# A decoder trunk's first mixer as one stage: projections, attention and output stage ordered together

## The edit

The first two stages go into the planner as one. While tile t's attention steps run, tile t+1's projections and tile t-1's output stage (now in pieces of 256 tokens) stand between them, and the planner picks the order on each engine and the PSUM bank of each product. Keys of all tiles stay in SBUF. Values go to HBM and come back through a ring of 10 buffers; the input weight (12 blocks of 256 columns) and the output stage's weights go to HBM once in bfloat16 and are re-read for every tile or piece through rings of 4 and 3 buffers. A value block holds 64 values, 64 ones, 64 values, so that one 128-wide product gives values and denominators of one head. The running sums over older tiles are rescaled by one factor per query block before a tile's own keys come in. Reciprocals of denominators are taken as exp(-ln x) on ScalarE. Weights of the first feed-forward network are loaded as parts of the mixer's memory come free. The stages behind it compute as before.

```diff
-def attention_order():
-
-    steps = [(t, c, b) for t in range(NTILE) for c in range(4) for b in range(4 * t + 4)]
-    out = [('bias', 0), ('aug', 0, 0), ('aug', 0, 1), ('aug', 0, 2), ('aug', 0, 3)]
-    out += [('qt', 0, c) for c in range(4)] + [('cv', 0), ('x', 0)]
-    places, n0 = {}, 0
-    for g, (t, c, b) in enumerate(steps):
-        if c == 0 and b == 0:
-            n0 = g
-            pieces = fill_of(t - 1) if t > 0 else []
-            if t == 7:
...
+NV, NW, NP, NSTG = 10, 4, 3, 3
...
+def windows_of():
+
+    at, out = 22.0, []
+    for t in range(NTILE):
+        pe = 13.6 * (t + 1) + 2 + (46 if t < 7 else 0) + (27 if t == 0 else 0) + (40.5 if t > 0 else 0) + (30 if t in (2, 3) else 0)
+        act = 20.6 * (t + 1) + 14 + (22 if t > 0 else 0)
+        d = max(pe, act) * 1.06
+        out.append((at, d))
+        at += d
+    return out, at
...
+def pre_jobs(o, t, at, span):
...
+            dep = uses_of(*old) + ([('wb', old[1])] if old[0] == 0 else []) if old else []
+            a = at + step * (i - 3)
+            if t == 0:
+                o.add('POOL', ('wl', t, blk), 1.0, -60 + i, dep, mb=1.05)
+                o.add('SP', ('wb', blk), 0.3, -20 + i, [('wl', t, blk)], mb=0.52)
+            else:
+                o.add('SP', ('wl', t, blk), 0.3, a, dep + [('wb', blk)], mb=0.52)
+    for i, p in enumerate(('k', 'v')):
...
+            o.add('PE', ('A' + p, t, s), PE_US(16, 256), a, [('xe', t, s), ('wl', wt, p.upper() + '0'), ('wl', wt, p.upper() + '1')], banks=[('A' + p, t, s)])
+            old = before_in(STAGED, STAGED_AT, (p, t, s), NSTG)
+            free = [('so',) + old, ('sc' + old[0],) + old[1:]] if old else []
+            o.add('DVE' if p == 'k' else 'ACT', ('A' + p + 's', t, s), DVE_US(512), a, [('A' + p, t, s)] + free, frees=[('A' + p, t, s)])
+            o.add('SP', ('so', p, t, s), 0.3, a, [('A' + p + 's', t, s)], mb=0.26)
+            if p == 'k':
+                kold = [('AkT', t, s // 2 - 1)] if s >= 2 else [('AkT', t - 1, 1)] if not z and t > 0 else []
+                o.add('POOL', ('sck', t, s), 0.7, a, [('Aks', t, s)] + kold)
+            elif z:
+                o.add('POOL', ('scv', t, s), 0.7, a, [('Avs', t, s)])
+            else:
+                vold = [('Avo', t, s - 2)] if s >= 2 else [('Avo', t - 1, s + 2)] if t > 0 else []
+                o.add('POOL', ('scv', t, s), 0.7, a, [('Avs', t, s)] + vold)
+                o.add('SP', ('Avo', t, s), 0.3, a, [('scv', t, s)], mb=0.2)
...
+def attention_jobs(o, t):
+
+    at, span = WIN[t]
+    nsteps = 16 * (t + 1)
+    for c in range(4):
+        for j in range(t + 1):
+            old = before_in(V_SEQ, V_AT, (t, c, j), NV)
+            a = at + span * (c * (4 * t + 4) + 4 * j) / nsteps
+            o.add('SP', ('vl', t, c, j), 0.3, a - 12, [('Avo', j, s) for s in range(4)] + ([('PV', STEP_AT[old[0], old[1], 4 * old[2] + 3])] if old else []), mb=0.2)
+        for b in range(4 * t + 4):
+            g = STEP_AT[t, c, b]
+            a = at + span * (g - STEP_AT[t, 0, 0]) / nsteps
+            own = b >= 4 * t
+            q = 512 - max(0, b - 4 * t) * 128
+            us = q / 2400 + (max(0, q - 128) / 2400 if own else 0) + 0.02
+            o.add('PE', ('S', g), us, a, [('Aqe', t, c), ('Ake', b // 4, 1)] + ([('Aau', t)] if own else []) + ([('E', g - 2, 1)] if g >= 2 else []),
+                  banks=[('s', g, 0), ('s', g, 1)])
+            for e in range(2):
+                o.add('ACT', ('E', g, e), q / 1200 + 0.22, a + 0.1, [('S', g), ('Abi', t)] + ([('PV', g - 4)] if g >= 4 else []), frees=[('s', g, e)], table='exp')
+            if own:
+                o.add('DVE', ('M', g), 0.37, a + 0.2, [('E', g, 0), ('E', g, 1)])
+            dep = [('M', g)] if own else [('E', g, 0), ('E', g, 1)]
+            if b == 4 * t and t > 0:
+                dep.append(('sc', t, c))
+            if b > 0:
+                dep.append(('PV', g - 1))
+            o.add('PE', ('PV', g), 2 * q / 2400 + 0.01, a + 0.3, dep + [('vl', t, c, b // 4)], banks=[('o', t, c, 0), ('o', t, c, 1)] if b == 0 else [])
+            if b == 4 * t - 1:
+                o.add('DVE', ('sc', t, c), 2 * DVE_US(512), a + 0.3, [('PV', g), ('Afx', t)])
+        g = last_step(t, c)
+        a = at + span * (g + 1 - STEP_AT[t, 0, 0]) / nsteps
+        older = [('at',) + ((t, c - 1) if c > 0 else (t - 1, 3))] if t + c > 0 else []
+        o.add('ACT', ('dl', t, c), 2 * ACT_US(512), a, [('PV', g)] + older, table='exp')
+        o.add('ACT', ('dr', t, c), ACT_US(512), a, [('dl', t, c)], table='exp')
+        slot = [('ao', t, c - 2)] if c >= 2 else [('ao', t - 1, c + 2)] if t > 0 else []
+        o.add('DVE', ('at', t, c), 2 * DVE_US(512), a, [('dr', t, c)] + slot, frees=[('o', t, c, 0), ('o', t, c, 1)])
+        o.add('SP', ('ao', t, c), 0.3, a, [('at', t, c)], mb=0.13)
...
+def post_jobs(o, p, at, span):
...
+        o.add('SP', ('pw', p, k), 0.3, at + u * (-6 + (2.2 * k if k < 4 else 24 + 2 * (k - 4) if k < 6 else 30 + 3 * (k - 6))), dep + [('pwst', kx) for kx in range(8)], mb=0.52)
+    norm = lambda k, m: ('P%d' % k, p)
+    for m in range(4):
+        a = at + 2.2 * u * m
+        o.add('PE', ('pwo', p, m), PE_US(16, n), a, cat + [('pw', p, m)], banks=[('pr', p, 0, m)])
+        post_residual(o, p, 0, m, a, w2, i)
+    post_norm(o, p, 0, at + 10 * u, n, i)
...
+        older = [('pox', p, 0)] if hp else [('pox', prev, 1)] if prev is not None else []
+        o.add('ACT', ('pdl', p, hp), ACT_US(w2), a, [('pom', p, hp)] + older, frees=[('pd', p, hp)], table='exp')
+        o.add('ACT', ('pdr', p, hp), ACT_US(w2), a, [('pdl', p, hp)], table='exp')
+        o.add('DVE', ('pox', p, hp), DVE_US(w2), a, [('pdr', p, hp)] + ([('pmo', prev, 3)] if prev is not None else [('mE',)]), frees=[('po', p, hp)])
+    for m in range(4):
+        a = at + u * (44 + 1.4 * m)
+        o.add('PE', ('pmo', p, m), PE_US(8, n), a, [('pox', p, 0), ('pox', p, 1), ('pw', p, 6 + m // 2)], banks=[('pr', p, 1, m)])
+        post_residual(o, p, 1, m, a, w2, i)
...
+def plan_mixer(o):
...
+        o.add('POOL', ('pwst', k), 1.2, WIN[0][0] - 8 + 2 * k, [], mb=2.0)
+    pre_jobs(o, 0, 0.0, 22.0)
+    memory_jobs(o, WIN[0][0] + 12)
+    for t in range(1, NTILE):
+        at, span = WIN[t - 1]
+        pre_jobs(o, t, at, span * 0.92)
+        if t == 2:
+            pre_jobs(o, 'S', at, span * 0.92)
+    for t in range(NTILE):
+        attention_jobs(o, t)
+    at, span = WIN[2]
+    sample_jobs(o, at + 4, span * 0.85)
+    for p in PIECES:
+        if p == 'S':
+            at, span = WIN[3]
+            post_jobs(o, p, at + 0.05 * span, 60)
+            continue
+        t = p // 2
+        if t < 7:
+            at, span = WIN[t + 1]
+            post_jobs(o, p, at + span * (0.12 + 0.45 * (p % 2)), max(60.0, 0.5 * span))
+        else:
+            post_jobs(o, p, ATT_END + 6 + 16 * (p % 2), 40)
+
...
+    plan_mixer(o)
+    last = len(STEPS) - 1
+    done = [('Ab', 7, 3), ('Ag', 7, 3), ('Ah', 7, 3), ('Acb', 7, 3), ('Aco', 7, 2), ('Aco', 7, 3), ('Acum', 7), ('Acy', 7), ('Alo', 7), ('Acs', 7), ('Aqe', 7, 3), ('Ake', 7, 1)]
+    done += [('so', p, 7, s) for p in 'kv' for s in range(4)] + [('Avo', 7, s) for s in range(4)] + [('Abi', 7), ('scat', 7)]
+    o.add('POOL', ('prE',), 0.1, WIN[6][0], done)
+    o.add('POOL', ('aE',), 0.1, ATT_END - 200, [('PV', last), ('S', last), ('at', 7, 3), ('ao', 7, 2), ('ao', 7, 3), ('sc', 7, 3), ('Aau', 7), ('Afx', 7), ('prE',)])
+    o.add('POOL', ('pE',), 0.1, ATT_END - 200, [('psp', 14), ('psp', 15), ('pnrm', 15, 1, 1), ('pmo', 15, 3), ('pT', 15, 1, 1)])
+    g_free = lambda j: [('aE',)] if j < 6 else [('prE',)]
+    ffn_weight_jobs(o, 0, ATT_END - 60, g_free, lambda b: [('prE',)] if b == 0 else [('pE',)])
+    f0 = ATT_END + 8
+    ffn_jobs(o, 'F0', f0, 86)
+    gmlp_jobs(o, f0 + 950, 54)
...
-                    for e_ in range(2):
-                        mm(PS[4][64 * e_:64 * e_ + 64, qlo:512], lhsT=Vs[:, b, c * 128 + 64 * e_:c * 128 + 64 * e_ + 64], rhs=Pb[g % 4][:, e_, qlo:512], start=first, stop=end)
-                    for e_ in range(2):
-                        last = mm(PS[5][64 * e_:64 * e_ + 64, qlo:512], lhsT=ones_b[:, 0:64], rhs=Pb[g % 4][:, e_, qlo:512], start=first, stop=end)
...
+                    for e in range(2):
+                        po = take(('o', t, c, e), ('dve', ('at', t, c)), ('act', ('dl', t, c))) if b == 0 else PS[PLACE['o', t, c, e]]
+                        last = mm(po[:, qlo:512], lhsT=VR[slot][:, b % 4, 64 * e:64 * e + 128], rhs=Pb[g % 4][:, e, qlo:512],
+                                  start=(b == 0), stop=(b in (4 * t - 1, 4 * t + 3)), skip_group_check=(own and t > 0))
+                    last.then_inc(*pe.done(it))
...
+                    run(out=Rc[0:64, :], in_=bank(('o', t, c, 0))[64:128, :], func=AF.Ln)
+                    run(out=Rc[64:128, :], in_=bank(('o', t, c, 1))[0:64, :], func=AF.Ln).then_inc(*act.done(it))
+                elif kind == 'dr':
+                    _, t, c = it
```

(114 more changed lines are left out.)

2100 lines of the change are left out of this document (1221 added, 879 removed), and 3 rows, old and new, of the table names.

## The computation

```python
def even_projections(x, w_in, b_f):
    z = x @ w_in
    q, k, v, f, h, bg, cg = jnp.split(z, EVEN_SPLITS, axis=-1)
    logf = jax.nn.log_sigmoid(f + b_f)
    return q, k, v, logf, cg * h, bg
...
s = jnp.einsum('bqhd,bkhd->bhqk', qb, k) * scale + (cq[..., :, None] - c_t[..., None, :])
s = jnp.where(kpos[None, :] <= qpos[:, None], s, -jnp.inf)
p = jax.nn.softmax(s, axis=-1)
att = jnp.einsum('bhqk,bkhd->bqhd', p.astype(v.dtype), v)
...
conv = bg * causal_short_conv(hist, conv_w[e])
mix_p = jnp.concatenate([att, conv], axis=-1) @ w_out_even[e]
yp = post_norm(yp, mix_p, ln_g[layer, 0], ln_b[layer, 0])
yp = post_norm(yp, memory_attention(yp, mk, mv, mem_w_q[layer], mem_w_o[layer]), ...)
yp = post_norm(yp, swiglu(yp, ffn_w_gate[layer], ffn_w_up[layer], ffn_w_down[layer]), ...)
```

## The kernel as it stood

| | |
|---|---|
| time, median of 2 runs | 5084.14 us (4838.49 and 5329.79) |
| profiled execution, time | 4848.51 us |
| its span, slowest core | 4846.9 us (cores 4803.0 to 4846.9) |
| TensorE busy | 3985.7 us, 82% |
| ScalarE, VectorE, GpSimd busy | 1964.5, 1955.1, 1089.5 us |
| HBM read, written | 270.15 MB, 113.65 MB |
| mean granted TensorE clock, 8 cores | 0.902 to 0.911 |

### Profiler output for the unedited kernel

The page is one execution under the profiler, slowest core; times in us unless marked ns, Lnnn a source line. Parts: engine busy times, 40 slices in busy tenths (PEclk is TensorE's granted clock), DMA queues, the critical chain, the costliest instruction groups (busy, mean ns, idle before and its releaser), DMA issues.

```text
span 4846.9 us, 68805 instructions; the slowest of 8 cores (4803.0 to 4846.9 us)
## 1 busy us (share of the span) xinstructions
PE 3985.7 (82%) x24182; PEld 2054.4 (42%) x24326; DVE 1955.1 (40%) x2726; ACT 1964.5 (41%) x3518; POOL 1089.5 (22%) x1021
## 2 busy tenths in 40 slices
PE   6999555565677867529999999988888799999998
PEld 3544221111122212106666666644444456666666
DVE  2333344555444544332232232367677522322322
ACT  2333222353566746202232232367677632322323
POOL 1000024224224132430110101144555511001001
PEclk8899676787898988759999999989899899999999
DMA  9333711011001010654111111621222961111110
GB/s 182 113 130 125 119 40 43 7 39 42 13 33 41 5 36 20 89 93 71 40 48 45 40 59 37 124 65 45 59 66 71 149 109 40 34 60 40 33 56 25
DMA packets 271940, 301.33 MB, mean 62 GB/s; under 512 B 20076, under 2 KB 220920, under 8 KB 271608
## 3 DMA queue, kind: packets, MB, share of 16 engines
q0 software_dynamic: 133232, 86.92, 13.8%
q1 hardware_dynamic: 138376, 209.99, 13.3%
HBM read 270.15 MB, written 113.65 MB: 79 GB/s over the span
## 4 chain that ended last, share of the span: by engine, by line
PE 67%; DVE 9%; issue 8%; DMA 6%; POOL 5%; ACT 4%; DVEq 0%; SPq 0%; another core or an unknown queue 0%; POOLq 0%; ACTq 0%
PE ps L673 39%; PE ps L940 13%; PE ps L824 2%; POOL big L1766 2%; PE ps L806 2%; PE ps L1017 2%; DVE big L1582 2%; POOL big L1750 2%; DMA big<-x 1%; PE ps L826 1%; DMA x<-big 1%; DVE big L1568 1%; DVE big L1625 1%; PE ps L1064 1%; PE ps L1026 1%
## 5 line engine op out<-in xcount | busy, mean ns | idle before, releaser
L673 PE MATMUL ps<-big 128*128 128x384 bf16 (+4 forms) x12376 | 2215.5, 337 | 209.1 <-DMA big<-x 49.0
L673 PEld LDWEIGHTS ps<-big 128*128 128x128 bf16 x12488 | 1186.2, 99 | 1186.4 <-issue 333.7
L1194 ACT ACTIVATE big<-ps,big 128x512 bf16<-128x512 f32 (+3 forms) x1152 | 661.6, 668 | 507.5 <-PE ps L811 414.2
L940 PE MATMUL ps<-big 128*128 128x384 bf16 (+1 forms) x3872 | 625.4, 324 | 0.0
L1640 DVE TENSOR_TENSOR big<-ps,big 128x384 bf16<-128x384 f32 (+1 forms) x484 | 264.6, 551 | 877.6 <-PE ps L673 759.7
L1239 ACT ACTIVATE big<-ps 128x384 f32<-128x384 f32 (+1 forms) x484 | 233.6, 483 | 703.9 <-PE ps L673 686.3
L940 PEld LDWEIGHTS ps<-big 128*128 128x128 bf16 x3872 | 379.6, 98 | 241.9
L1248 ACT ACTIVATE big<-big 128x384 f32<-128x384 f32 (+1 forms) x352 | 173.4, 514 | 656.4 <-DVE big L1605 582.4
L1605 DVE SCALAR_TENSOR_TENSOR big<-big,ps 128x384 f32<-128x384 f32 (+1 forms) x352 | 190.1, 547 | 591.0 <-PE ps L940 535.7
L824 PE MATMUL ps<-big 128*64 128x512 bf16 (+3 forms) x1152 | 245.4, 422 | 215.1 <-DVE big L1499 115.0
L1863 POOL TENSOR_TENSOR big<-big 128x384 bf16<-128x384 f32 (+1 forms) x176 | 176.8, 1009 | 773.3 <-DVE big L1605 724.1
(11 more groups left out here) (213 smaller groups left out, 3682.1 us busy)
## 6 DMA issues: line engine op xcount, KB each, us to landing
big<-x SPq DMA_DIRECT2D x30, 1536.0 KB, 7.2
x<-big SPq DMA_DIRECT2D x16, 2048.0 KB, 9.3
x<-big SPq DMA_DIRECT2D x20, 1536.0 KB, 6.7
big<-x POOLq DMA_DIRECT2D x30, 768.0 KB, 7.6
big<-xp SPq DMA_DIRECT2D x32, 512.0 KB, 7.6
big<-x SPq DMA_DIRECT2D x8, 2048.0 KB, 9.8
yp<-big SPq DMA_DIRECT2D x64, 256.0 KB, 2.2
big<-fg POOLq DMA_DIRECT2D x22, 512.0 KB, 17.8
```

Of the source, the lines that this page charges most:

```text
L673: i = mm(out, lhsT=lhs(kc), rhs=rhs(kc), start=(kc == first), stop=(kc == last))
L940: last = mm(ps[:, 0:n], lhsT=dw(m // 2)[:, kc, (m % 2) * 128:(m % 2) * 128 + 128], rhs=HT[:, kc, 0:n], start=(kc == 0), stop=(kc == 21))
L1194: run(out=Pb[g % 4][:, e_, qlo:512], in_=bank(('s', g, e_))[:, qlo:512], func=AF.Exp, bias=biasb[t % 2][:, b, h:h + 1], scale=0.125).then_ ...
```

## On the chip

Faster: a run takes 10.0% less time than it did.

The kernel with the change took 4480.39 us (median of 11 runs, 4351.56 to 4918.42), the kernel before 5257.11 us (median of 10 runs taken beside them). Both medians hold runs in which the cores of one die had a lower TensorE clock; without those, which the times of the experiments leave out too, the times are 4352 to 4362 us (4373 us in the profiled execution) against 4838 to 4846 us, a ratio of 0.900 (95% interval 0.899 to 0.902). The profiled execution took 4373.23 us, 475 us less than the one before, with a span of 4371.7 us.

The account below looks back on a forecast made before the run. The prediction took TensorE to bound the merged stage: a floor of 1305 us at 84% filling gives 1550 us, plus 2677 us of unchanged later stages, 4227, say 4230 us, range 4080 to 4480.

Parts of the forecast that it names:

- The main cause: Ahead of the feed-forward stage: projections (545 us, TensorE 86% busy) move into the gaps of attention (1431 us, TensorE at 66%).
- The later stages stay: Behind the span's first 2170 us: the remaining 2677 us were claimed to stay as they were.
- TensorE sets the new stage, with a clock of 0.92 and a busy time to match: Merged stage: TensorE's 1464 us at clock 0.82 become 1305 at 0.92; ScalarE about 1000, VectorE falls from 930.
- How full TensorE can be kept: Merged stage: a static order over five engines with re-reads from HBM was taken as 84% filling, giving 1550 us.
- One product for values and denominators, counted as nothing: Attention: same columns streamed as before, assuming the four half-width products ran side by side in pairs; nothing counted.
- Reciprocals: Memory heads and attention outputs: 64 reciprocals of 3.36 us, 215 us, leave VectorE; some 100 us come to ScalarE.
- The forecast's strongest rival: Merged stage: SyncE's and GpSimd's in-order queues block one another, attention steps wait for transfers; about 5000 us, slower given 0.03.

## Review

### Why the direction was right and the size missed

In this part the attention stretch is the time from the first exponential of the attention to the last, and the tail is the time behind it up to the start of the second feed-forward tile.

**The main cause.** The profiled execution became 475 us shorter (4847 to 4372 us), and the largest part of it that was shown is that TensorE gets projections to do while attention and the output stage leave it idle. With projections held back from the attention steps alone, and all else kept, the kernel took 4536.83 us, 168 us more by its ratio to the kernel before; held back from the output stage's pieces too, 4661 to 4676 us, 306 us more. Up to 111 us of the second figure can be paid at its seven changes between projections and attention, where TensorE is idle that long in all and the kernel before had one, so mixing is worth about 168 to 306 us. The forecast named this cause; no other part that was undone gave back more than some 40 us.

**The later stages stay.** Right: from the start of the second feed-forward tile on, 2612.9 us before and 2612.7 us after.

**TensorE sets the new stage, with a clock of 0.92 and a busy time to match.** Right. Up to the second feed-forward tile the clock is 0.92, and TensorE is busy 1379 us; the forecast's 1305 us end with its stage, at 2170 us of the old profile, and with the 64 busy us from there to the second feed-forward tile they make 1369. ScalarE and VectorE were forecast at about 1000 us and under 930, and came to 985 and 734. Within the stage the clock is uneven. In the attention stretch it is 0.95 with TensorE busy 86%; it was 0.81 with 66% before, and in the run without any mixing 0.90 with 77%. That is no rule for every stretch: with the loads at the start in another order, the first 81 us had TensorE busy 42% at 0.94.

**How full TensorE can be kept.** This step failed. The forecast took TensorE to be busy 84% of a stage of 1550 us, which leaves it 1550 - 1305 = 245 us idle, wherever they lie. Measured to the second feed-forward tile (1614 us by the forecast, its 1550 and the same 64), the work took 1759 us, 145 us more, and TensorE was idle 380 us of it. In the attention stretch it is idle 189 of 1368 us, so its filling was judged well (86%). The start is idle for 95 of 150 us and the tail for 97 of 241 us. Work can be moved only where there is other work: the first tile's projections have no attention to run beside, and behind the last attention step only two output pieces and the first feed-forward tile are left. The old profile showed both ends: in its tail of 259 us TensorE was idle 146 us, and in its first 150 us, with the DMA engines busy 0.82, 44 us. The change took only 18 us off the tail, and the start became emptier. With the 2613 us of the rest, 1759 us make the profiled span of 4372 us.

The 4352 to 4362 us of the changed kernel lie some 125 us above the forecast's 4230, inside its range of 4080 to 4480. The median of all runs, 4480.39 us, lies 0.39 us outside: that these 0.39 us fell on that side is chance, the 125 us are not.

**What holds the ends.** At the start the DMA engines are full. With the output stage's weights and the memory heads' loads moved behind the first tile's weights, the first exponential came at 81 instead of 150 us, and the second attention tile ended at 407 instead of 404 us: no gain. The wait had moved to weights that the second tile reads (29 us), with the DMA engines busy 0.93 and 0.85 of the time on either side of that first exponential. That the amount of bytes is the cause fits this, but no run had fewer. The Trainium skill states in "Trainium Kernel Development and Optimization", Key Constraints, that transfers issued from several engines run on the same 16 DMA engines and interleave. The trace agrees: up to that first exponential GpSimd's queue took 61.5% of the 16 engines' time and SyncE's 30.8%. In the tail the down-projection's weights can only be loaded into memory that the last output piece leaves, and TensorE waits 43 us for them; the 21 us wait for the first feed-forward input was one of place in the queue and fell to 4 us when it went first.

**One product for values and denominators, counted as nothing.** The assumption behind that (half-width products stream in pairs) held, the price of nothing did not. With two half-width products in place of each, a step's products took 0.55 us instead of 0.52: half-width ones do stream side by side. "TensorEngine Tiling (Array Packing)" of the Trainium skill, Tiling Modes, says as much, with two independent tiles of 128x64; the trace agrees. But the kernel took some 40 us more (4403 to 4414 us). The steps' 0.03 us make 17 of them, and the mean time from a full-width product of another stage to the value products, 0.23 us instead of 0.14 at some 290 places, makes 27 us. So the one product has a share in the gain that was forecast as none.

**Reciprocals.** Right that they leave VectorE and are not what bounds it: with them back, VectorE was busy 842 instead of 656 us of the attention stretch and the kernel took 40 us longer.

**What stays open.** Mixing (168 to 306 us), the product and the reciprocals (40 each) leave 90 to 230 us if they add up, which was not tried. Several parts were not undone alone. The old trace has, in its attention stretch, 137 us of TensorE waiting for GpSimd's chain of sums ahead of each norm, which the new kernel shortens by adding four partial sums on TensorE. It has 215 us of value products waiting for VectorE (masks 115, a copy of the denominators 100), and for some 150 of these VectorE was in the output stage's norms; the new kernel does these in pieces of half the size, with most of scale and shift on GpSimd. And the planner now picks the PSUM bank of each product, where the output stage had two of its own.

The forecast's strongest rival, that the queues of SyncE and GpSimd with their many more transfers would block one another (about 5000 us), did not show: in the attention stretch TensorE waits 20 us for the attention output read back and 18 us for the input weight, though 144 MB more are read.

### What to carry to other kernels

When a change lets stages overlap, forecast three parts apart: the middle, where TensorE's busy time at the clock that a well filled stretch gets (0.95 here) sets the floor, and the two ends, where there is nothing to overlap with. Read the ends of the old profile, their idle time and what is loaded there, and keep them in the sum unless the change gives them work or takes bytes from them. And a busy share of 66% at a clock of 0.81 hid two gains here: the idle time and the clock.

### What was not expected of the hardware

The first exponential 69 us earlier bought nothing at all, with the DMA engines busy 0.93 of the first 81 us and 0.85 of the 326 us behind them. Four half-width products cost only 0.03 us more than two full-width ones in a step, but some 0.09 us more each time they follow a full-width product, and 40 us in the whole kernel. VectorE's reciprocal of 128x512 takes 3.35 us, where a logarithm or exponential of that shape takes 0.63 us on ScalarE, and 186 us more of work on VectorE beside a TensorE that is 86% busy cost only 40 us.
